# Sample rows' retention states kept transposed and stepped by ScalarE and VectorE, not TensorE

**Trace summary.** The page is one execution under the profiler, slowest core; times in us unless marked ns, Lnnn a source line. Parts: engine busy times, 40 slices in busy tenths (PEclk is TensorE's granted clock), DMA queues, the critical chain, the costliest instruction groups (busy, mean ns, idle before and its releaser), DMA issues.

```text
span 2289.7 us, 43800 instructions
## 1 busy us (share of the span) xinstructions
PE 2274.0 (99%) x18824; PEld 2264.1 (99%) x18824; DVE 1596.8 (70%) x2395; ACT 1015.4 (44%) x1125; POOL 0.2 (0%) x4
## 2 busy tenths in 40 slices
PE   9999999999999999999999999999999999999997
PEld 8999999999999999999999999999999999999997
DVE  8987865766665666666779888666666665666666
ACT  6434754433444333443544356444333444343444
POOL 0000000000000000000000000000000000000000
PEclk9999999999999999999999999999999999999999
DMA  8656465555555555555565455555555555555543
GB/s 297 212 166 200 159 204 184 184 184 185 184 176 184 185 183 188 183 174 186 194 208 202 162 202 167 196 184 175 194 185 184 185 177 182 186 184 188 182 173 113
DMA packets 119233, 426.04 MB, mean 186 GB/s; under 512 B 15488, under 2 KB 15744, under 8 KB 119040
## 3 DMA queue, kind: packets, MB, share of 16 engines
q1 hardware_dynamic: 112704, 407.95, 53.0%
q10 hardware_dynamic: 6336, 15.29, 1.9%
HBM read 413.71 MB, written 9.48 MB: 185 GB/s over the span
## 4 chain that ended last, share of the span: by engine, by line
PE 98%; DVE 1%; DMA 0%; ACT 0%; issue 0%; DVEq 0%; ACTq 0%
PE bank L599 32%; PE bank L601 32%; PE bank L600 32%; PE bank L728 0%; PE bank L755 0%; DMA raw<-in_weights 0%; DVE xl L873 0%; PE bank L719 0%; DVE x L1314 0%; DVE wl L831 0%; DMA gains<-in_gains 0%; PE bank L684 0%; PE bank L697 0%; PE bank L746 0%; PE bank L675 0%
## 5 line engine op out<-in xcount | busy, mean ns | idle before, releaser
L276 ACT ACTIVATE wh<-raw 128x1024 fp32r<-128x1024 f32 x768 | 813.4, 1062 | 1208.7 <-PE bank L601 1195.0
L599 PE MATMUL bank<-xh,wh 128*128 128x264 f32 x4224 | 1201.7, 284 | 2.2 <-DVE wl L831 1.2
L601 PE MATMUL bank<-xh,wl 128*128 128x264 f32 x4224 | 1191.5, 282 | 0.0
L600 PE MATMUL bank<-xl,wh 128*128 128x264 f32 x4224 | 1189.3, 282 | 0.0
L831 DVE TENSOR_TENSOR wl<-raw,wh 128x1024 fp32r<-128x1024 f32 x768 | 915.8, 1219 | 13.5 <-ACT wh L276 6.7
L599 PEld LDWEIGHTS bank<-xh,wh 128*128 128x128 f32 x4224 | 792.8, 188 | 7.3 <-issue 3.6
L600 PEld LDWEIGHTS bank<-xl,wh 128*128 128x128 f32 x4224 | 794.8, 188 | 0.4
L601 PEld LDWEIGHTS bank<-xh,wl 128*128 128x128 f32 x4224 | 793.5, 188 | 0.0
L601 PE MATMUL bank<-mh,wl 128*128 128x264 f32 x1920 | 544.4, 284 | 0.0
L599 PE MATMUL bank<-mh,wh 128*128 128x264 f32 x1920 | 542.3, 282 | 0.0
L600 PE MATMUL bank<-ml,wh 128*128 128x264 f32 x1920 | 541.6, 282 | 0.0
(11 more groups left out here) (214 smaller groups left out, 668.2 us busy)
## 6 DMA issues: line engine op xcount, KB each, us to landing
raw<-in_weights SPq DMA_DIRECT2D x768, 512.0 KB, 4.2
s_own<-in_ret_state ACTq DMA_DIRECT2D x4, 512.0 KB, 3.5
k<-in_ret_state ACTq DMA_DIRECT2D x4, 512.0 KB, 4.6
out_new_ret_sample<-s_own ACTq DMA_DIRECT2D x4, 512.0 KB, 5.4
out_new_ret_sample<-k ACTq DMA_DIRECT2D x4, 512.0 KB, 5.1
x<-in_x_in SPq DMA_DIRECT2D x3, 528.0 KB, 7.8
dg<-in_ffn_state ACTq DMA_DIRECT2D x2, 528.0 KB, 3.3
out_new_ffn_sample<-dg ACTq DMA_DIRECT2D x2, 528.0 KB, 3.1
```

The costliest lines, as they stand in the source:

```text
L276: act.activation(blocks(wh, i), chunk_in(i), ACT.Copy).then_inc(hi_made, 1)
L599: pe.matmul(out, w_hi, rh, start=first, stop=False)
L600: pe.matmul(out, w_hi, rl, start=False, stop=False)
L601: return pe.matmul(out, w_lo, rh, start=False, stop=last)
```

**Old kernel.**

| what | value |
|---|---|
| time, median of 3 runs | 2291.42 us (2291.28 to 2291.61) |
| the profiled execution: its time, its span | 2291.49 us, 2289.7 us |
| granted TensorE clock | 0.998 of full |
| PE busy; share of the chain that ended last | 2274.0 us (99%); 98% |
| DVE busy, ACT busy | 1596.8 us (70%), 1015.4 us (44%) |
| HBM, over the span | 185 GB/s |
| L831, one chunk's low part on DVE | 1219 ns, x768 |
| L276, one chunk's high part on ACT | 1062 ns, x768 |
| L1072, half a head's state step on DVE | 680 ns, 8 in a layer |

**Task.**

```python
def step(s, qkv):                      # sample rows: one position, chunk = 1, so state_decay is 1
    qc, kc, vc = qkv
    scores = jnp.einsum('bhid,bhjd->bhij', qc, kc) * decay_mask
    o = jnp.einsum('bhij,bhjv->bhiv', scores, vc) + jnp.einsum('bhid,bhdv->bhiv', qc, s) * inner_decay
    s = s * chunk_decay + jnp.einsum('bhjd,bhjv->bhdv', kc * state_decay, vc)
    return s, o
```

**Patch.** The states are passed in and out with the value channel on the partitions (the host turns them). TensorE only turns the key and query columns of the 8 sample rows; ScalarE copies them out, writes them to a scratch tensor in HBM, and reads each head's 8 key rows and 8 query rows back onto all 128 partitions (512 KB each). ScalarE multiplies the key rows by v (one value per partition and row) into two banks, VectorE steps the states with them, multiplies the new states by the query rows into the same banks, and sums along the free axis to the output column. TensorE's outer products and state reads are gone.

```diff
-        kv8 = spare(dg, 0, 2 * HEADS * P).rearrange("p (c h d) -> p c h d", c=2, h=HEADS)
-
-        vd_v = [spare(mh, t, B * CH).rearrange("p (b v) -> p b v", b=B) for t in (8, 12)]
-        kv_parts = spare(ml, 8, 2 * HEADS * P).rearrange("p (c h d) -> p c h d", c=2, h=HEADS)
-        kv_rows = flat(cg)[:, 0:2 * HEADS * KV_ROWS].rearrange("p (c h r) -> p c h r", c=2, h=HEADS)
-        kv_hi = spare(ml, 12, 2 * HEADS * P).rearrange("p (c h d) -> p c h d", c=2, h=HEADS)
+        rows_v = flat(dg)[0:B, 0:2 * HEADS * P].rearrange("p (c h d) -> p c h d", c=2, h=HEADS)
+        rows_dram = nc.dram_tensor("sample_rows", (DEPTH, 2, HEADS, B, P), F32, kind="Internal").ap()
+
+        def spread(h, c):
+
+            return flat((mh, ml)[h % 2])[:, (8 + 4 * c) * T:(8 + 4 * c) * T + B * P].bitcast(F32)
...
+        def products(h):
+
+            return bank[:, (6, 4)[h % 2]:(8, 6)[h % 2], :].rearrange("p c n -> p (c n)").rearrange("p (b d) -> p b d", b=B)
...
-                def h_kv8():
+                def h_rows():
                     on("scored", l)
-                    act.activation(kv_hi, bank[0:KV_ROWS, 6:8, :].rearrange("p c (h d) -> p c h d", h=HEADS), ACT.Copy)
-                    for c in range(2):
-                        i = act.activation(kv8[:, c, :, :], bank[0:KV_ROWS, 6 + c, :].rearrange("p (h d) -> p h d", h=HEADS),
-                                           ACT.Copy, scale=low_row[c])
-                    i.then_inc(S["kv8_ready"].sem, 1)
+                    act.activation(rows_v, bank[0:B, 6:8, :].rearrange("p c (h d) -> p c h d", h=HEADS), ACT.Copy)\
+                        .then_inc(S["rows_ready"].sem, 1)
+                    on("rows_ready", l)
+                    act.dma_start(rows_dram[l:l + 1, :, :, :, :].rearrange("a c h b d -> b (a c h) d"),
+                                  flat(dg)[0:B, 0:2 * HEADS * P].rearrange("p (n d) -> p n d", d=P)).then_inc(rows_stored, 16)
+
+                def load_spread(h):
+                    def f():
+                        act.wait_ge(rows_stored, l * 16 + 16)
+                        if h > 1:
+                            on("head_read", l, h - 1)
+                        for c in range(2):
+                            row = rows_dram[l:l + 1, c:c + 1, h:h + 1, :, :].rearrange("a c h b d -> (a c h) (b d)")
+                            act.dma_start(spread(h, c), row.broadcast_to([P, B * P])).then_inc(spread_loaded[h % 2], 16)
+                    return f
+
+                def h_kv(h):
+                    def f():
+                        act.wait_ge(spread_loaded[h % 2], l * 64 + (h // 2) * 32 + 32)
+                        if h == 0:
+                            on("s1_ready", l)
+                        elif h == 1:
+                            on("o_ready", l)
+                        else:
+                            on("head_read", l, h - 1)
+                        key = spread(h, 0).rearrange("p (b d) -> p b d", b=B)
+                        for b in range(B):
+                            i = act.activation(products(h)[:, b, :], key[:, b, :], ACT.Copy, scale=v[:, h, SEQ + b:SEQ + b + 1])
+                        i.then_inc(S["kv_ready"].sem, 1)
+                    return f
...
-                def h_o8():
-                    on("o8_summed", l)
-                    act.activation(v[:, :, SEQ:T], bank[:, 6, 0:HEADS * B].rearrange("p (h b) -> p h b", h=HEADS), ACT.Copy)\
-                        .then_inc(S["o8_ready"].sem, 1)
-                    on("o8_ready", l)
+                def h_osq():
+                    on("head_read", l, HEADS)
...
-                        on("state_read", l, h - 1)
+                        on("head_read", l, h - 1)
...
-                         (15, swap(k, 15, "k_swap", "q_rope")), (20, h_vt), (21, h_kv8), (24, h_rp), (25, h_o),
-                         (27, lambda: store_s(0)), (27, h_gelu), (28, lambda: store_s(1)), (29, reload_s(2)),
-                         (30, reload_s(3)), (30, lambda: store_s(2)), (31, lambda: store_s(3)), (32, h_ln_sq), (32, h_dg), (33, h_o8),
+                         (15, swap(k, 15, "k_swap", "q_rope")), (20, h_vt), (21, h_rows), (22, load_spread(0)), (22, load_spread(1)),
+                         (24, h_rp), (24, h_kv(0)), (25, h_o), (26, lambda: store_s(0)), (26, load_spread(2)), (26, h_kv(1)),
+                         (27, h_gelu), (28, reload_s(2)), (28, lambda: store_s(1)), (28, load_spread(3)), (28, h_kv(2)),
+                         (29, reload_s(3)), (30, lambda: store_s(2)), (30, h_kv(3)), (32, lambda: store_s(3)), (32, h_ln_sq), (32, h_dg), (33, h_osq),
...
-                    for b0 in (6, 7):
+                    for b0, src in ((6, k), (7, q)):
                         for h in range(HEADS):
-                            i = pe.transpose(bank[0:KV_ROWS, b0, h * P:(h + 1) * P],
-                                             kv_rows[:, b0 - 6, h, :], ident)
+                            i = pe.transpose(bank[0:B, b0, h * P:(h + 1) * P], src[:, h, SEQ:T], ident)
                     i.then_inc(S["scored"].sem, 1)
 
                 def chunk_states():
 
-                    on("kv8_ready", l)
+                    on("rows_ready", l)
...
-                def outer(h):
-
-                    on("v_diag", l, h + 1)
-                    if h == 0:
-                        on("o_ready", l)
-                    else:
-                        on("s_new", l, h)
-                    for c in range(2):
-                        i = pe.matmul(bank[:, 4 + c, :], kv_parts[:, 0, h, :],
-                                      vd_v[h % 2][:, 4 * c:4 * c + 4, :].rearrange("p b v -> p (b v)"), start=True, stop=True)
-                    i.then_inc(S["outer"].sem, 1)
-
-                def read_state(h):
-
-                    def row(b):
-                        if b == 0:
-                            on("s_new", l, h + 1)
-                        i = pe.matmul(bank[:, 6, h * B + b:h * B + b + 1], states(h)[:, b, :],
-                                      q[:, h, SEQ + b:SEQ + b + 1], start=True, stop=True)
-                        if b == B - 1 and h == HEADS - 1:
-                            i.then_inc(S["o8_summed"].sem, 1)
-                        elif b == B - 1:
-                            i.then_inc(S["state_read"].sem, 1)
-                    return row
...
-                         27: [lambda: outer(0)], 28: [lambda: outer(1)],
-                         30: [lambda: outer(2)], 31: [lambda: outer(3)],
                          33: [column_sum(e[:, 0, :], "ln_sq_added", "ln_var")],
                          34: [head_sums], 35: [gates(0, "o_ln", "ga")], 36: [gates(1, "r_sig", "gx")]}
 
-                mean_of_a, third_state = column_sum(e[:, 2, :], "a_pairs", "ln_mean"), read_state(2)
-
-                def mean_and_state(b):
-                    third_state(b)
+                mean_of_a = column_sum(e[:, 2, :], "a_pairs", "ln_mean")
+
+                def mean_behind(b):
                     if b == 2:
                         mean_of_a()
 
-                beside = {29: read_state(0), 30: read_state(1), 32: mean_and_state, 33: read_state(3)}
+                beside = {32: mean_behind}
...
-                    for c, src in ((0, k), (1, v)):
-                        dve.tensor_copy(kv_rows[:, c, :, :].rearrange("p h (r b) -> p h r b", b=B),
-                                        src[:, :, SEQ:T].unsqueeze(2).broadcast_to([P, HEADS, 3, B]))
                     on("kv_turned", l)
                     tt(kt_v, bank[:, 4:6, :].rearrange("p c (h d) -> p c h d", h=HEADS),
                        decay_t.unsqueeze(1).unsqueeze(3).broadcast_to([P, 2, HEADS, CH]), ALU.mult)\
@@ -1042,35 +1030,23 @@
 
                 def prompt_states():
                     on("s_summed", l)
+                    dve.wait_ge(rows_stored, l * 16 + 16)
                     dve.tensor_copy(s1_v, bank[:, 6, :].rearrange("p (h d) -> p h d", h=HEADS))
                     dve.drain()
                     for h in range(HEADS):
                         stt(rp_v[:, h, :], s1_v[:, h, :], GAMMA[h] ** CH, bank[:, 7, h * P:(h + 1) * P], ALU.mult, ALU.add)
                     dve.drain().then_inc(S["s1_ready"].sem, 1)
 
-                def kv_split():
-
-                    on("kv8_ready", l)
-                    for c in range(2):
-                        stt(kv_parts[:, c, :, :], kv_hi[:, c, :, :].bitcast(F32), high_row[c], kv8[:, c, :, :], ALU.mult, ALU.add)
-                    dve.drain()
-
-                def v_diag(h):
+                def head(h):
                     def f():
-                        if h > 1:
-                            on("outer", l, h - 1)
-                        tt(vd_v[h % 2], kv_parts[:, 1, h, :].bitcast(F32).unsqueeze(1).broadcast_to([KV_ROWS, B, CH]),
-                           batch_t.unsqueeze(2).broadcast_to([KV_ROWS, B, CH]), ALU.mult).then_inc(S["v_diag"].sem, 1)
-                    return f
-
-                def s_new(h):
-                    def f():
```

(41 more changed lines are left out.)

**After the run.** The edit saved 0.62% of the run time.

The changed kernel takes 2277.23 us (median of 4, 2277.07 to 2277.42) against 2291.50 us: 14.3 us faster, a ratio of 0.9938 with a 95% interval of 0.9926 to 0.9949. The forecast was 2275 us in 2269 to 2284.

What follows compares the result with a forecast made beforehand. TensorE was taken to set the time, busy in all but a few microseconds. Removing 21.5 us of its work gives 2270 us without new waits; 5 us of waiting for VectorE makes 2275 us, range 2269 to 2284.

Steps and rivals of the forecast that it cites:

- The price of TensorE's work: TensorE, per layer: four outer products at 0.86 us and 32 state reads at 0.23 us, 10.8 us; 21.5 us in both layers.
- The place of the waiting: TensorE waits for the layer norm's channel sums behind the third and fourth head: 1 to 4 us per layer, likeliest 2.5.
- A head's three passes: VectorE, per head: three new passes over 1024 elements, about 1.2 us each, some 3.8 us with drains.
- the whole stretch of the heads: Four heads' stretch: VectorE sheds about 8 us, takes up 11.4; about 41 us of work meets TensorE's 35.
- The blame: Forecast tied TensorE's waiting at the layer norm's sums, 5 us in all, to VectorE's added passes per head.
- The rival: Spread rows land late, ScalarE holds up weights by over 11 us per layer: 2295 us or more; chance of slower 0.04.

**Why the prediction was right, and which term was too small.**

**The main cause.** TensorE was the path, and the outer products and state reads that were taken from it cost 10.3 to 10.5 us per layer. Of that the kernel keeps 6.8 (the stretch from the prompt's outputs to the head sums went from 66.07 us to 59.26 and 59.29), because TensorE now waits 3.4 us in each layer for VectorE, at the two channel sums of the layer norm. In two layers: 13.6 us of the 14.3 us measured.

**The price of TensorE's work was nearly right.** It was read from distances between starts: 0.86 us for an outer, 0.23 for a read, 10.8 us per layer (the forecast wrote 21.5 us for both layers; twice 10.8 is 21.6). With the state work left out of TensorE and VectorE both, the kernel took 2272.07 us against 2291.87, with 1.8 us of waits left: 21.6 us, of which about 0.8 us lie behind the last matmul and not in these tiles. In the tiles it is 10.5 us per layer, and in the changed kernel 10.3, so the forecast's price was 0.3 to 0.5 us too high. The length of a record would have misled: a one-column read has a record of 0.28 us that overlaps its neighbours, as an ordinary matmul has at a cost of 0.12, and what the read costs is the 0.59 us to the next read less three ordinary steps of 0.12. The Trainium skill, "TensorE: Matmul & The Clock Gate", section "LDWEIGHTS (loading the stationary operand)", puts a weight load at its columns over 1.2, in nanoseconds. For 128 columns that is an estimate of 107 ns, and 213 ns for the two records of a read; the trace's 0.23 us between starts agrees, while the record of one such load, 0.19 us, is longer and overlaps the next. One column to multiply does not make such a matmul cheap.

**The place of the waiting was right, its size was not.** The forecast had TensorE wait 2.5 us per layer for the layer norm's sums, 5 us in all; it waited 2.13 us for the mean and 1.31 us for the squares, 3.4 per layer and 6.9 in all. That term, 1.9 us too small, is most of the miss of 2.2 us. A head's three passes took what had been put down for them: 1.22, 1.23 and 1.22 us, about 3.9 us with the drains against 3.8. VectorE's timeline of the changed kernel, one head between two tiles:

```profile
181.46 2.35 DVE L822 TENSOR_TENSOR wl<-raw,wh 128x1024 fp32r<-128x1024 f32 x2
183.73 1.22 DVE L1044 SCALAR_TENSOR_TENSOR k<-k,bank 128x1024 f32<-128x1024 f32 x1
185.06 1.23 DVE L1046 TENSOR_TENSOR bank<-k,ml 128x1024 f32<-128x1024 f32 x1
186.37 1.22 DVE L1048 TENSOR_REDUCE v<-bank 128x8 f32<-128x1024 f32 x1
187.71 0.43 DVE L839 TENSOR_TENSOR dg<-bank,rs 128x264 f32<-128x264 f32 x1
```

The Trainium skill, "VectorE: DVE Perf Modes", section "The TRN2 errata — SBUF-src ops pay a fixed extra latency per instruction", gives (N+151)/0.96 ns for an fp32 tensor_tensor add. For 1024 elements that is an estimate of 1224 ns; the trace agrees, with 1.23 us for the multiply here and 1.22 us for a weight split.

No idle time stands between the lines above, nor from the take of tile 26 to the sum of squares, whose two ends are these:

```profile
174.85 0.43 DVE L839 TENSOR_TENSOR cg<-bank,rs 128x264 f32<-128x264 f32 x1 [1.58 <-PE bank L621]
...
218.70 0.43 DVE L1078 TENSOR_TENSOR e<-e 128x264 f32<-128x264 f32 x1
```

VectorE is the path for these 44.2 us (to 219.05, where its next work starts), in which TensorE's own work, without the 3.4 us of waiting, takes 40.8. The size was missed because the forecast weighed the whole stretch of the heads, 41 us of work against 35, and then guessed how much of the difference the work ahead would hide. What sets it is the list from the last idle moment of VectorE to the sum that TensorE asks for. One more pass of 1.23 us behind tile 26 cost 3.0 us in two layers (2280.23 us); the same pass at the first head, ahead of tile 26, where VectorE was idle, cost 0.4, and in one of the two layers nothing.

**The blame was placed too narrowly.** The forecast put the waiting down to the three new passes per head. With TensorE's state work taken out of the kernel before and VectorE's old work kept, the kernel took 2277.43 us, no better than the change: it waited 2.48 us per layer for the mean and then ran some microseconds at half clock. VectorE's old list for these tiles was already longer than TensorE's bare tiles, 31.1 us against 29.7 from the take of tile 26 to the mean, and it stood idle 1.1 us in between, 0.92 of it for ScalarE; TensorE's own extra matmuls had hidden that. With the new passes that list is 31.9 us to the mean, only 0.8 us longer. Up to the sum of squares, behind the fourth head, it is 44.2 us where the old list had 40.8 us of work, and there the new passes do count. Leaving all of VectorE's state work out of the kernel before as well gives 5.7 us more (19.8 us gained against 14.1, each beside before on its own chip), and leaving the readout of two heads out of the changed kernel gives 5.1 us.

**The rival did not come.** The forecast's way to end slower was that the rows spread from HBM land late and ScalarE holds up the weights. They took 6.0 and 8.5 us to land (medians), with 337 GB/s moved from 180 to 203 us. ScalarE stood idle 5.7 us ahead of its products in the whole run; TensorE had no wait for ScalarE, and none for a weight chunk beyond the 1.2 us at the start of the run that the kernel before has too.

**What to carry to other kernels.**

When work is taken from the engine that sets the time, price it by distances between starts, and then ask which engine has the longest list between two meetings with it: the second-longest list, hidden until then, sets the new time. Count that list from the last moment at which its engine was idle, not over a whole stage. And leave two short waits alone rather than join them: the same debt in one wait cost 3.8 us more here.

**What the runs showed of the hardware.**

A wait of TensorE can cost more than its length. In the changed kernel it stood still 2.13 us and 1.31 us, and the granted clock stayed at 1.00 (2.4 GHz). After standing still 2.48 us, in the run with only TensorE's state work gone, the clock was 0.50 (1.2 GHz) from 208 to 210 us and the matmuls came 0.22 us apart instead of 0.12; after 3.69 us, with the mean summed a tile later, it was 0.50 from 218 to 224 us. The cost of it can hide: with the third head's sum done twice, the half clock fell into time in which TensorE would have waited for the squares anyway, all of it in the second layer (the tiles took 1.3 us longer there, the length of the pass) and, by an estimate from the stretches, about half in the first (2.3 us longer). The Trainium skill, "TensorE: Matmul & The Clock Gate", section "What's actually happening", says that the throttled state is the default and activity releases it. The traces agree in part: the half clock came where TensorE had stood still, behind the waits above and behind the last matmul (0.50 from 2270 to 2275 us in the changed kernel). That a run starts throttled they don't show: the granted clock is 1.00 from 0 to 10 us.
